# The second layer's modulation rows move from TensorE to VectorE, and ten expert tiles are begun among the image gates

**Profiler page.** The page is one execution under the profiler, slowest core; times in us unless marked ns, Lnnn a source line. Parts: engine busy times, 40 slices in busy tenths (PEclk is TensorE's granted clock), DMA queues, the critical chain, the costliest instruction groups (busy, mean ns, idle before and its releaser), DMA issues.

```text
span 3882.8 us, 61716 instructions
## 1 busy us (share of the span) xinstructions
PE 3769.3 (97%) x21514; PEld 3160.4 (81%) x21514; DVE 2874.2 (74%) x5194; ACT 1608.3 (41%) x2462; POOL 88.0 (2%) x101
## 2 busy tenths in 40 slices
PE   8999999999999999999999999999979999999998
PEld 7896799557977888888888888888748888888887
DVE  7533275996888799999897777777475997777776
ACT  5301052233138444444494444444332194444443
POOL 0000000000000000000000000000400000000000
PEclk9999999999999999999999999999989999999999
DMA  5214454475434555555515555555775415555554
GB/s 195 104 51 155 137 202 152 165 226 188 139 117 147 195 196 192 195 195 189 195 60 191 193 189 189 190 191 195 176 254 175 168 60 195 189 189 192 190 190 151
DMA packets 203775, 666.32 MB, mean 172 GB/s; under 512 B 35920, under 2 KB 46176, under 8 KB 202480
## 3 DMA queue, kind: packets, MB, share of 16 engines
q1 hardware_dynamic: 166816, 602.47, 45.0%
q0 software_dynamic: 12496, 52.53, 4.4%
q10 hardware_dynamic: 24320, 9.37, 0.9%
HBM read 637.10 MB, written 26.15 MB: 171 GB/s over the span
## 4 chain that ended last, share of the span: by engine, by line
PE 91%; DVE 5%; DMA 2%; ACT 1%; issue 1%; SPq 0%; DVEq 0%; ACTq 0%
PE psum L1121 27%; PE psum L1107 17%; PE psum L1109 9%; PE psum L722 5%; PE psum L1200 4%; PE psum L747 4%; PE psum L662 3%; PE psum L1295 3%; PE psum L1391 2%; PE psum L1411 2%; PE psum L1189 2%; DMA ring<-in_w 2%; PE psum L783 2%; PE psum L1086 1%; PE psum L1166 1%; PE psum L1492 1%
## 5 line engine op out<-in xcount | busy, mean ns | idle before, releaser
L1121 PE MATMUL psum<-v_split,coef_split 128*128 128x512 f32 x4380 | 1057.3, 390 | 0.3 <-issue 0.3
L1107 PE MATMUL psum<-input_split,u_split 128*128 128x512 f32 x2872 | 1012.4, 391 | 0.0
L1121 PEld LDWEIGHTS psum<-v_split,coef_split 128*128 128x128 f32 x4380 | 797.3, 188 | 160.9 <-issue 1.6
L1109 PE MATMUL psum<-input_split,u_split 128*128 128x256 f32 x2872 | 809.2, 282 | 0.0
L1107 PEld LDWEIGHTS psum<-input_split,u_split 128*128 128x128 f32 x2872 | 538.8, 188 | 115.4
L1109 PEld LDWEIGHTS psum<-input_split,u_split 128*128 128x128 f32 x2872 | 542.1, 189 | 16.6
L2631 DVE TENSOR_REDUCE work<-psum 128x256 f32<-128x512 f32 x360 | 248.9, 691 | 371.2 <-PE psum L1109 369.6
L1803 ACT ACTIVATE work<-work 128x256 f32<-128x256 f32 x360 | 150.8, 419 | 870.0 <-DVE work L2631 870.0
L1587 ACT ACTIVATE v_split<-ring 128x1024 fp32r<-128x1024 f32 x366 | 389.4, 1064 | 241.0 <-PE psum L1121 236.0
L2626 DVE TENSOR_TENSOR u_split<-ring,u_split 128x1024 fp32r<-128x1024 f32 x378 | 460.6, 1218 | 9.6 <-ACT u_split L1587 9.6
L2626 DVE TENSOR_TENSOR v_split<-ring,v_split 128x1024 fp32r<-128x1024 f32 x366 | 444.6, 1215 | 4.4 <-ACT v_split L1587 4.4
(11 more groups left out here) (466 smaller groups left out, 4494.3 us busy)
## 6 DMA issues: line engine op xcount, KB each, us to landing
ring<-in_u SPq DMA_DIRECT2D x384, 512.0 KB, 3.2
ring<-in_v SPq DMA_DIRECT2D x384, 512.0 KB, 3.2
ring<-in_w SPq DMA_DIRECT2D x372, 512.0 KB, 3.7
scratch_inj<-stage ACTq DMA_DIRECT2D x16, 512.0 KB, 5.2
arena<-scratch_inj POOLq DMA_DIRECT2D x7, 1024.0 KB, 8.2
scratch_cm<-work POOLq DMA_DIRECT2D x8, 512.0 KB, 5.9
scratch_cm<-arena POOLq DMA_DIRECT2D x8, 512.0 KB, 4.9
arena<-scratch_parked POOLq DMA_DIRECT2D x4, 1024.0 KB, 8.0
```

Source lines behind the costliest of these rows:

```text
L1107: mm(bank(b), rows[:, 0, P * k:P * k + P], HR[:, k, :, :], start=(k == 0), stop=False, skip_group_check=True)
L1109: last = mm(bank(b)[:, 0:S], rows[:, 1, P * k:P * k + P], HR[:, k, 0, :], start=False, stop=(k == 7), skip_group_check=True)
L1121: last = mm(bank(2 + 2 * i + f), CFR[:, b, c, P * i:P * i + P], parts[:, v, 512 * f:512 * f + 512], start=(first and c == 0 and v == 0), s ...
```

**Old kernel.**

- median of 3 runs: 3888.14 us (3881.89 to 3892.04)
- the profiled execution: its own time: 3884.63 us
- its span: 3882.8 us
- PE busy: 3769.3 us, 97%
- DVE busy: 2874.2 us, 74%
- ACT busy: 1608.3 us, 41%
- chain that ended last, by engine: PE 91%, DVE 5%, DMA 2%
- its largest lines: L1121 27%, L1107 17%, L1109 9%
- DMA: 666.32 MB, 172 GB/s mean

**Computes.**

```
silu_c, silu_cc = silu(c), silu(c_ctx)          # two vectors of 1024
for i in range(2):
    mod_x = silu_c  @ ada_w[i] + ada_b[i]       # 1024 -> 6 x 1024: sh1 sc1 g1 sh2 sc2 g2
    mod_c = silu_cc @ ada_w[i] + ada_b[i]
    xn = rmsnorm(x, norm1_g[i]) * (1 + sc1) + sh1      # the same for ctx, with mod_c
    x  = x + g1 * mixer_i(xn, ...)              # i = 0: chunk mixer; i = 1: state-space mixer
    x  = x + g2 * peer(rmsnorm(x, norm2_g[i]) * (1 + sc2) + sh2)
    # ctx gets both additions in layer 0 only
out = rmsnorm(x, final_g)

def peer(h):      # 16384 experts; per token 8 heads x 16 chosen experts with softmax weights g
    act = gelu(h . u_tab[ids])
    return sum(g * act * v_tab[ids])
```

**Patch.**

1. `ada_x` and `ada_c` (48 slots) leave the ring and `modulation()` leaves PE, with its ACT copies and DVE additions. A tensor `ada2` holds the same matrix transposed: 48 pieces of 128 outputs x 1024 inputs.
2. In sweep 1 DVE does one `row_product` a tile, behind `low` of u, in tiles 30 to 125: it multiplies a piece (`ROWW`, two buffers in freed columns of the arena) by one condition vector spread over the partitions (`CONDS`) and sums along the row into a column of `tail` (`accum_out`). Two vectors by 48 pieces are 96 products. POOL loads the pieces, one for two tiles, each waiting for the product that last read its buffer. Behind the sweep DVE adds the bias once and makes the scales.
3. `AHEAD` becomes `(10, 10, 14)`: in the image gates PE does `up_ahead(0)`, ten pieces before `turn_choice`, eight behind it, then two a step; three filling matmuls (`keep_busy(3, 1)`) go. POOL parks the image input (`first`) before `X`, and brings it back to `INPUT`; DVE waits for the first of these before it overwrites the place.
4. In the state-space mixer PE does `keep_busy(44, 4)` (44 matmuls of 512 columns whose result is not used) in place of 48 parts, and most injection matmuls write their 64 columns twice (128 columns).
5. Small: the condition vectors are loaded and given their silu at the start, stored, and read back spread over partitions.

```diff
-PARKED = (48, 64, 80)
-AHEAD = (0, 10, 14)
+PARKED = (80, 96, 112)
+AHEAD = (10, 10, 14)
@@ gpsimd
-            pool.wait_ge(sem("inputs_scaled"), 3 * KD_)
-            park(parked, X, 1)
+            pool.wait_ge(sem("inputs_shifted"), 3 * KD_)
+            park(first, HT, 2)
+            park(parked, X, 3)
             pool.wait_ge(sem("inputs_shifted"), 4 * KD_)
-            park(waiting, HTC, 2)
+            park(waiting, HTC, 4)
+            unpark(INPUT, first, 1)
...
+            pool.wait_ge(sem("coef_ready"), NEXP + ROWS_FROM - 6)
+            unpark(CONDS.rearrange("p c k -> p (c k)"), io["silu_conds"]...to_broadcast([P, 2 * D]), NH + 4)
+            for n in range(NROWS):
+                if n >= 2:
+                    pool.wait_ge(sem("rows_done"), 2 * n - 2)
+                pool.dma_start(ROWW[n % 2], io["ada2"][n]).then_inc(sem(f"batch_loaded{n % 2}"), 16)
             pool.wait_ge(sem("coef_ready"), 2 * NEXP - 8)
@@ tensor, peer_image
-                beside = modulation()
                 keep_busy(4, 7)
...
+                beside = up_ahead(0)
                 fill(beside, 10)
                 turn_choice(KK)
+                fill(beside, 8)
                 L.take("chosen_evacuated")
-                keep_busy(3, 1)
                 for n in range(32):
                     build(n, n % 2, n < 2)
-                    fill(beside, 1 if n % 2 else 2)
+                    fill(beside, 2)
                 sweep(0)
@@ tensor, inject and behind it
-                        last = mm(PS(INJ_SUMS[q] + P * g + 64 * r, 64), BATCHES[q][0][:, g, r, :],
-                                  UG[:, 8 * q + g, :], start=(g % 4 == 0 and r == 0), stop=True,
-                                  skip_group_check=True)
+                        n = 1 if g % 4 == 3 and r else 2
+                        last = mm(PS(INJ_SUMS[q] + P * g + 64 * r, n, 64), BATCHES[q][0][:, g, r, :],
+                                  over(UG[:, 8 * q + g, :], n, 1), start=True, stop=True, skip_group_check=True)
...
-            pe.wait_ge(sem("modulation_operands"), 5)
-            rows = modulation()
-            fill(rows, 48)
+            keep_busy(44, 4)
             L.take("scanned")
@@ vector, split_experts
+                    def row_product(i, m, c):
+
+                        if c == 0:
+                            dve.wait_ge(sem(f"batch_loaded{m}"), i * 16 + 16)
+                        stt(ROWP, ROWW[m], 1.0, CONDS[:, c, :], ALU.mult, ALU.mult,
+                            accum_out=tail[:, bass.ds(i * 4 + (96 + 2 * m + c), 1)]).then_inc(sem("rows_done"), 1)
...
+                        for i in L.loop(NROWS // 2, 8):
+                            for b in range(4):
+                                steady(i * 4 + (j0 + b), b % 2)
+                                row_product(i, b // 2, b % 2)
@@ vector, peer_image and peer_text
                 dve.wait_ge(sem("inputs_shifted"), 4 * KD_)
+                dve.wait_ge(sem("x_parked"), 32)
                 L.do(cp(TH, HTC))
...
                 split_experts(1, FIRST_ROW[1])
+                dve.wait_ge(sem("rows_done"), 2 * NROWS)
+                L.do(tt(MOD[:, 1], MOD[:, 1], over(col("ada_b", 48, 48), 2, 2), ALU.add))
+                for m in range(2):
+                    L.do(scaled(1, m))
                 add_sums(1, 0, 1)
```

150 lines of the change are left out of this document (63 added, 87 removed).

**After the run.** The kernel now needs 0.95% less time.

The changed kernel takes 3854.04 us in the median of 6 runs (3849.68 to 3855.96), the kernel before 3890.72 (6 runs beside them, 3881.89 to 3896.85): the ratio is 0.9905, 95% interval 0.9895 to 0.9915. The forecast was 3856, the range 3846 to 3873. Later runs of both kernels, added to these, give 3854.4 (10 runs) and 3886.7 (30 runs), so the gain is nearer to 32 us than to the 36.7 of the first comparison (a comparison is a set of kernels timed side by side). The profiled execution has a span of 3854.2 us, 28.6 less than the 3882.8 of before.

What follows compares the result with a forecast made beforehand. PE, busy 97% of the span, was taken as the bound, DVE in the recurrence. Terms -23.6, -5.6, -0.8, 0 and 0 sum to -30.0 us: 3854.6 from the profiled execution, 3858.1 from the median; forecast 3856, range 3846 to 3873.

Steps and rivals of the forecast that it cites:

- Image sweep, -23.6: Image sweep: ten up halves begun ahead leave it, so it takes the text sweep's 684.23 us, not 707.85: -23.6 us.
- Image gates, -5.6: Image gates: 32 builds at the text gates' 2.65 us pace plus two breaks, 86.7 us instead of 92.3: -5.6.
- Rival (c): Begun tiles bring less: image gates keep their old pace, the sweep's opening costs twice the text's; 3866 us, chance 0.08.
- Head of the gates, -0.8: Before the image gates' first build: eight up matmuls replace three filling ones, first build at 1134.4 instead of 1135.22: -0.8 us.
- Text gates, 0: Text gates and what lies ahead of them: no term in the sum, forecast change 0 us.
- Row products, 0: Text sweep: 96 row products fit DVE's idle 1.285 us a tile and 2.3 us of lag: 0 us.
- R: Time one row product adds to DVE's tile in the text sweep: 1.13 to 1.32 us, 1.45 at the upper end.
- Rival (b): Text sweep: the row product runs at half rate, 2.26 to 2.45 us, and DVE bounds 96 tiles; about 3955 us, chance 0.08.
- Pieces, 0: Text sweep: loading the row products' pieces adds 48 GB/s to 192 and delays nothing: 0 us.
- Recurrence, -1.4: Recurrence: PE's 48 parts leave, so the readout starts at ACT's last state copy, 2881.9 instead of 2883.31: -1.4 us.
- The sign that was named: Recurrence: a PE gap of 11 us whose end is ACT's state copy.
- Readout, +1.3: Readout: after PE's idle 11 us it starts colder, some 5 to 5.5 us at half clock instead of 2.8: +1.3 us.

Runs made afterwards that it cites:

- second pair: A second profiled execution of the kernel before and of the changed kernel, both unedited: spans 3888.5 and 3852.7 us.
- tiny_rows: Changed kernel with each row product and piece load cut from 1024 to 8 columns: 3849.43 us, ratio to before 0.9906.
- double_rows: Changed kernel with a plain product of 1024 columns added ahead of each row product: 3927.13 us, ratio to before 1.011.
- extra256: Changed kernel with a plain product of 256 columns added ahead of each row product: 3852.44 us, ratio to before 0.9908.

**Why the prediction was right, and where it was not.**

The forecast of 3856 us came out of the right stages, and its two main terms hold: the image sweep gave its 23 us and the row products cost nothing. That it lies within 2 us of the median is in part luck. In the first pair of profiles the sum misses the change by only 1.4 us, because misses cancel: +2.0 in the image gates, +1.7 in the text gates and +0.6 in the image sweep against -2.6 in the readout and -0.7 ahead of the gates. The second pair moved by 5.8 us more than forecast. The terms one by one:

- **Image sweep, -23.6.** Measured -23.0 and -23.9. Taking one sweep as the measure of the other was sound. The 0.9 us between the two executions of after lie in the sweep's head: from 1226 to 1236 the granted clock is 0.75 in one and 0.84 in the other.
- **Image gates, -5.6.** Mis-sized: -3.6 and -4.9. Pace 2.65 and both breaks (1.91 and 0.52) came as said. The term had copied the text gates' breaks from an execution in which the clock held behind them; in the first profile of after it fell, for 1.4 us. Without a fall the gates take 87.33, 0.6 over the 86.7 forecast. Rival (c), that something other than the filling set the old pace, is refuted: PE was busy 82.00 of 82.00 us there. It is ACT's round of scalings and copy that sets the new one, and the prediction did not name it.
- **Head of the gates, -0.8.** Measured -0.9, with eight up matmuls at a recovering clock in 5.56 us, between the 3.4 and the 6.9 of the bounds.
- **Text gates, 0.** Not in the sum, and +1.7, +1.6. In the changed kernel's first profile the build behind the break at 1953.63 takes 2.77 us, where the like one before takes 2.02. In the kernel before the clock fell too, behind its break at 1953.94. The same stage, with the same code, takes 100.9 to 104.0 over eight profiles, so that the change lengthened it is not shown.
- **Row products, 0.** Right, and the deciding term. Predicted: idle ahead of `total` down from 1.285 to about 0.1, product 1.2 us. Measured: 0.27 and 1.220. R is so 1.02, below the least of the three values considered (1.13): the accumulator's read runs beside the next instruction, and part of the old idle was the delay of a release that DVE no longer stands waiting for. The last is argued, though tiny_rows points to it: with a product of 0.160 us in each tile the idle time is 1.30, no shorter than the 1.285 without any. The edge is confirmed by double_rows, which lies beyond it; extra256 shows 0.3 us of room. Rival (b), the half rate for a scalar-tensor-tensor with two f32 sources in SBUF, is refuted by the 96 rows at 1.220 us for 1024 columns, the same as a plain product's 1.22.
- **Pieces, 0.** Right: 231 instead of 192 GB/s; a v slot lands in 3.3 us in the median where it was 3.2, and PE has no wait.
- **Recurrence, -1.4.** Right for the first pair (-1.3), mis-sized for the kernel (-7.8 in the second pair, and -9.3 without the text sweep's start, where the clock happened to differ the other way). The term was the lag of the readout behind ACT's state copy, 1.41 us in the one execution that was read and 7.75 in the other, and the words "PE did not set the end" hid that this lag was PE's parts. There was a sign in the rows: PE busy for half of the stage at a clock of 0.80, each part waiting for a transfer; such a lag may well hang on the clock that the execution gets. The sign that was named, a gap of PE of 11 us ended by ACT, came as 8.85: the 44 fillings took 39.70 us and started 2.05 us behind the last injection.
- **Readout, +1.3.** In the first pair the sign is wrong (-1.3): the readout of before had its own pauses (parts between its matmuls) and a granted clock of only 0.90, and after was at half clock for 4 us and not for 5 to 5.5. Against the second execution of before it is +0.9. The term the forecast did not have, the linear layer behind it, is +0.2 and +0.3.
- **The median.** It moved by 36.7 in the first comparison, 33.5 in the last, the two profile pairs by 28.6 and 35.8. The profiled execution of before, 3884.63, lies in the lower half of its runs (3879 to 3897); the removed parts are one source of that spread. That they are the only one was not shown.

**What to carry to other kernels.**

A stage that only idles and waits should be read in more than one execution before a term says who ends last: here PE's last parts lagged ACT's last copy by 1.4 us in one execution and by 7.8 in the other. To price work for an engine with slack, take its idle time a tile and the plain duration of the nearest instruction, then confirm the edge by adding a known amount; work moved into it is free up to that edge and costs in full beyond. Filling that stopped 8.9 us before the wait ended bought almost nothing (44 fillings: 0.7 us); filling that reached it bought the whole stage at full clock. And before PE's gaps are filled, look at which engine is never idle there: in the gates it was ACT, and the break stayed whatever PE did meanwhile.

**What was not expected of the hardware.**

- The read of VectorE's accumulator is a row of 0.083 us that starts together with the next instruction when that one waits for nothing.
- A matmul of 64 moving f32 columns, each with a new weight, takes as long as one of 128 in this chain: 3.79 us for 16 matmuls (32 records) in both. The weight loads fill the stretch: PEld is busy 7.37 of the 7.40 us from 2793.9 to 2801.3 in the changed kernel.
- Whether the clock falls behind an idle stretch of a given length differs between executions of one program: behind 1.9 us in the image gates it fell in three of eight profiles (gates 88.7) and held in five (87.3), and behind 0.70 us ahead of the last injections it fell in one of fourteen, for 12 us in all.
- A gelu among the gates' scalings on ACT costs a table load of 1.28 us besides its own 1.02 the first time (step 10), and no load the second (step 26).
